# Two idle weight slots lent to the expert gather as row buffers, and U rows asked for one group ahead in layer 0

### What does this kernel compute?

```python
def peer_ffn(h, wq, subkeys, u, v):
    ...  # scores against the sub-keys; top 16 of 256 sums in each of 8 heads
    eidx = jnp.take_along_axis(cidx, pos, axis=-1)
    gate = jax.nn.softmax(top, axis=-1).astype(h.dtype)
    ...
    def block(args):                        # 128 tokens
        hk, ek, gk = args
        act = jax.nn.gelu(jnp.einsum('ted,td->te', u[ek], hk), approximate=False)
        return jnp.einsum('te,ted->td', gk * act, v[ek])
```

### What was edited?

The two slots of the ring are cut into eight pieces of 1024 floats: four more U buffers and four more V buffers. A row now takes the buffer that has been unused longest instead of the next in turn. The first groups of U (those asked for before the loop, now including the one asked for ahead) use only the own U buffers, and so do the last 12 (layer 0) or 16 (layer 1) U rows; the last 8 (10) V rows use only the own V buffers. SyncE starts the two weight tiles of the next stage only when the last row in a lent piece has been used. Layer 0 asks for U one group ahead, as layer 1 did.

```diff
 class Rings:
+    U_SPARE, V_SPARE = 4, 4
...
-ROW_RINGS = (Rings(6, 8, 0), Rings(8, 10, 1))
+ROW_RINGS = (Rings(6, 8, 1), Rings(8, 10, 1))
+
+class RowBuffers:
+    def __init__(self, signals, own, spare, count, first, last):
+        self.base = [sig.at(0) for sig in signals]
+        self.slot, self.before, self.round, used = [], [], [], [-1] * (own + spare)
+        for n in range(count):
+            wide = first <= n < last
+            s = min(range(own + spare if wide else own), key=lambda b: used[b])
+            self.slot.append(s)
+            self.before.append(used[s])
+            self.round.append(self.slot.count(s))
+            used[s] = n
+            signals[s].passed(16)
+        self.signals = signals
+        self.spare_until = max(used[own:], default=-1)
+
+    def landed(self, n):
+        s = self.slot[n]
+        return self.signals[s].sem, self.base[s] + 16 * self.round[n]
+
+    def groups_before(self, n):
+        return self.before[n] // GROUP + 1
...
 class Experts:
-        self.u_slots, self.v_slots, self.lead = rings.u, rings.v, rings.lead
+        self.v_slots, self.lead = rings.v + Rings.V_SPARE, rings.lead
...
+        count = self.total * GROUP
+        self.u = RowBuffers(m.u_in, rings.u, Rings.U_SPARE, count, (self.early + self.lead) * GROUP, count - 2 * rings.u)
+        self.v = RowBuffers(m.v_in, rings.v, Rings.V_SPARE, count, 0, count - rings.v)
...
     def ask_u(self, pool, g):
-        needed = max(self.u_dots_needed(g * GROUP + r) for r in range(GROUP))
+        needed = max(self.u.groups_before(g * GROUP + r) for r in range(GROUP))
...
     def ask_v(self, pool, v):
         m = self.m
-        if v * GROUP >= self.v_slots:
-            pool.wait_ge(m.v_weighed.sem, self.at(m.v_weighed, v - self.v_slots // GROUP + 1))
+        needed = max(self.v.groups_before(v * GROUP + r) for r in range(GROUP))
+        if needed:
+            pool.wait_ge(m.v_weighed.sem, self.at(m.v_weighed, needed))
...
+    def sync(self, sp):
+        m = self.m
+        m.load(sp, m.used)
+        sp.wait_ge(m.dots_done.sem, self.at(m.dots_done, self.u.spare_until // GROUP + 1))
+        sp.wait_ge(m.v_weighed.sem, self.at(m.v_weighed, self.v.spare_until // GROUP + 1))
+        m.load(sp, m.used + RING)
...
 def peer(m, A, layer, norm_streams):
         VROWS = [m.sb(ctx, f"v_rows_{b}", [P, D]) for b in range(rings.v)]
+        spare = [m.ring[:, n * D // TILE_W, n * D % TILE_W:n * D % TILE_W + D] for n in range(Rings.U_SPARE + Rings.V_SPARE)]
+        UROWS += spare[:Rings.U_SPARE]
+        VROWS += spare[Rings.U_SPARE:]
...
             @block.sync
             def _(sp):
-                m.load(sp, m.used + RING)
+                experts.sync(sp)
```

More of the change, by code:

```diff
@@ L1861, in ask_u @@
             n = g * GROUP + r
-            pool.indirect_dma_start(self.UROWS[self.u_slot(n)][:, :], None, m.dram["u"],
-                                    bass.IndirectOffsetOnAxis(ap=self.IDX[:, n:n + 1], axis=0)).then_inc(m.u_in[self.u_slot(n)].sem, 16)
+            pool.indirect_dma_start(self.UROWS[self.u.slot[n]][:, :], None, m.dram["u"],
+                                    bass.IndirectOffsetOnAxis(ap=self.IDX[:, n:n + 1], axis=0)).then_inc(m.u_in[self.u.slot[n]].sem, 16)
     def ask_v(self, pool, v):
         m = self.m
-        if v * GROUP >= self.v_slots:
-            pool.wait_ge(m.v_weighed.sem, self.at(m.v_weighed, v - self.v_slots // GROUP + 1))
+        needed = max(self.v.groups_before(v * GROUP + r) for r in range(GROUP))
+        if needed:
+            pool.wait_ge(m.v_weighed.sem, self.at(m.v_weighed, needed))
             pool.sem_inc(m.rows_asked.sem, 1)
@@ L1871, in ask_v @@
             n = v * GROUP + r
-            pool.indirect_dma_start(self.VROWS[n % self.v_slots][:, :], None, m.dram["v"],
-                                    bass.IndirectOffsetOnAxis(ap=self.IDX[:, n:n + 1], axis=0)).then_inc(m.v_in[n % self.v_slots].sem, 16)
+            pool.indirect_dma_start(self.VROWS[self.v.slot[n]][:, :], None, m.dram["v"],
+                                    bass.IndirectOffsetOnAxis(ap=self.IDX[:, n:n + 1], axis=0)).then_inc(m.v_in[self.v.slot[n]].sem, 16)
+    def sync(self, sp):
[4 more added lines that the diff above has]
+        m.load(sp, m.used + RING)
     def gpsimd(self, pool):
@@ L1897, in dots @@
             n = g * GROUP + r
-            rows = self.UROWS[self.u_slot(n)]
-            dve.wait_ge(*self.u_landed(n))
+            rows = self.UROWS[self.u.slot[n]]
+            dve.wait_ge(*self.u.landed(n))
             dve.tensor_tensor_reduce(rows[:, :], rows[:, :], self.rows(), 1.0, 0.0, ALU.mult, ALU.add,
@@ L2023, in weigh @@
         for r in range(GROUP):
-            pe.wait_ge(*self.v_landed(g * GROUP + r))
-            rows = self.VROWS[(g * GROUP + r) % self.v_slots]
+            pe.wait_ge(*self.v.landed(g * GROUP + r))
+            rows = self.VROWS[self.v.slot[g * GROUP + r]]
             for half in range(2):
@@ L3409, in program @@
         A.tmp8 = m.sb(early, "tmp", [P, 24])
-        m.u_in = [Signal(m, f"u_in_{b}") for b in range(max(r.u for r in ROW_RINGS))]
-        m.v_in = [Signal(m, f"v_in_{b}") for b in range(max(r.v for r in ROW_RINGS))]
+        m.u_in = [Signal(m, f"u_in_{b}") for b in range(max(r.u for r in ROW_RINGS) + Rings.U_SPARE)]
+        m.v_in = [Signal(m, f"v_in_{b}") for b in range(max(r.v for r in ROW_RINGS) + Rings.V_SPARE)]
         m.cond_clear = Signal(m, "cond_clear")
```

### What did one profiled run look like?

The page is one execution under the profiler, slowest core; times in us unless marked ns, Lnnn a source line. Parts: engine busy times, 40 slices in busy tenths (PEclk is TensorE's granted clock), DMA queues, the critical chain, the costliest instruction groups (busy, mean ns, idle before and its releaser), DMA issues. The chain is left out here.

```text
span 3817.5 us, 41336 instructions
## 1 busy us (share of the span) xinstructions
PE 3179.7 (83%) x13252; PEld 2046.0 (54%) x13252; DVE 2486.2 (65%) x5350; ACT 1366.3 (36%) x2928; POOL 1649.8 (43%) x1731
## 2 busy tenths in 40 slices
PE   6988888777777777777978777777799999999999
PEld 4866643333333333323767432232378888889788
DVE  4266566677667777664475767776477577675675
ACT  3255321122222212212564211212165565555664
POOL 0010357777777777775120677777600120000300
PEclk8999989999999999999999999999999999999999
DMA  5243399999999999997263999999945334555254
GB/s 209 88 177 144 126 362 417 419 419 413 410 412 417 410 409 409 417 414 311 101 231 121 385 418 417 418 417 418 388 145 197 141 132 178 186 191 192 89 179 152
DMA packets 247029, 1095.76 MB, mean 287 GB/s; under 512 B 27296, under 2 KB 30752, under 8 KB 227616
## 3 DMA queue, kind: packets, MB, share of 16 engines
q0 software_dynamic: 221184, 805.40, 52.2%
q1 hardware_dynamic: 25632, 287.73, 20.6%
HBM read 1091.98 MB, written 1.05 MB: 286 GB/s over the span
## 5 line engine op out<-in xcount | busy, mean ns | idle before, releaser
L2027 PE MATMUL ps<-v_rows,diagonal 128*128 128x512 f32 x3072 | 1441.7, 616 | 463.2 <-ACT diagonal L1955 266.8
L1900 DVE CUSTOM_DVE_ANT_0 u_rows<-u_rows,ps 128x1024 f32<-128x1024 f32 x768 | 935.7, 1221 | 565.6 <-DMA u_rows<-in_u,experts 548.9
L2027 PEld LDWEIGHTS ps<-v_rows,diagonal 128*128 128x128 f32 x3072 | 568.8, 194 | 1315.2 <-issue 812.1
L1862 POOL DMA_INDIRECT u_rows<-in_u,experts x768 | 729.1, 949 | 343.9 <-issue 233.6
L1872 POOL DMA_INDIRECT v_rows<-in_v,experts x768 | 727.3, 947 | 247.0 <-issue 217.4
L1946 ACT ACTIVATE hidden<-hidden 128x2 f32<-128x2 f32 x384 | 77.5, 203 | 1521.9 <-DVEq L1902 1521.9
L2775 PE MATMUL ps<-h_high_low,weights_high 128*128 128x512 f32 x1408 | 493.0, 395 | 5.9 <-DVE h_high_low L2630 5.9
L3198 DVE TENSOR_TENSOR weights_low<-ring,weights_high 128x1024 fp32r<-128x1024 f32 (+1 forms) x328 | 403.2, 1241 | 2.7 <-ACT weights_high L3191 2.5
L2776 PE MATMUL ps<-h_high_low,weights_low 128*128 128x256 f32 x1408 | 393.3, 279 | 0.0
L3191 ACT ACTIVATE weights_high<-ring 128x1024 fp32r<-128x1024 f32 (+1 forms) x328 | 338.9, 1034 | 100.1 <-PE ps L2776 57.5
L2775 PEld LDWEIGHTS ps<-h_high_low,weights_high 128*128 128x128 f32 x1408 | 264.6, 188 | 68.1 <-DVE h_high_low L2630 5.8
(11 more groups left out here) (350 smaller groups left out, 4045.2 us busy)
## 6 DMA issues: line engine op xcount, KB each, us to landing
ring<-in_ffn_gu SPq DMA_DIRECT2D x44, 2048.0 KB, 8.2
ring<-in_w_in SPq DMA_DIRECT2D x26, 2048.0 KB, 8.2
ring<-in_w_mod SPq DMA_DIRECT2D x24, 2048.0 KB, 9.3
ring<-in_ffn_down SPq DMA_DIRECT2D x32, 1408.0 KB, 6.1
ring<-in_peer_wq SPq DMA_DIRECT2D x8, 2048.0 KB, 8.1
u_rows<-in_u,experts POOLq DMA_INDIRECT x768, 9.9
v_rows<-in_v,experts POOLq DMA_INDIRECT x768, 10.0
ring<-in_w_out SPq DMA_DIRECT2D x4, 2048.0 KB, 9.3
```

The source lines that it names most:

```text
L1862: pool.indirect_dma_start(self.UROWS[self.u_slot(n)][:, :], None, m.dram["u"], bass.IndirectOffsetOnAxis(ap=self.IDX[:, n:n + 1], axis=0)) ...
L1900: dve.tensor_tensor_reduce(rows[:, :], rows[:, :], self.rows(), 1.0, 0.0, ALU.mult, ALU.add, self.HID[:, t % 2, s + r:s + r + 1])
L2027: mm = pe.matmul(self.A.ps[:, self.Y_BANK + half, :], self.DIAG[:, (g % DIAGONALS) * GROUP + r, :], rows[:, half * 512:(half + 1) * 512], ...
```

### How long did it take before?

| quantity | before |
|---|---|
| time, median of 3 runs | 3821.5 us (3819.2 to 3825.66) |
| profiled execution: time, span | 3819.52 us, 3817.5 us |
| busy over the span: PE, DVE, ACT, POOL | 83%, 65%, 36%, 43% |
| DMA traffic | 1095.76 MB, mean 287 GB/s |
| of it gathered rows (queue q0) | 805.40 MB, 221,184 packets |
| u_rows issues, v_rows issues | 768, 768 |
| an issue until its row has landed, median | 9.9 us, 10.0 us |
| DVE L1900 idle for a DMA of u_rows | 548.9 us |
| expert loop of layer 0, about | 520 to 1798 us |
| expert loop of layer 1, about | 2120 to 2773 us |

### What did the forecast say?

The prediction took both expert loops to be bound by the DMA engines. Its terms, 7 + 2 + 5 + 5 - 1 - 4 = 14 us less, gave 3807 us, in a range of 3796 to 3819.

### What happened to the run time?

Run time went up by 0.57%.

The changed kernel took 3845.2 us (median of 8 runs, 3842.1 to 3850.0) against 3822.9 us for the kernel before on the same chips (8 runs): ratio 1.0057, 95% interval 1.0046 to 1.0068. It is slower by some 22 us where 14 us less were forecast. Its profiled execution took 3838.3 us, with a span of 3836.4 us. The computation is the same, and so are the bytes: 1095.76 MB.

The account below looks back on a forecast made before the run.

Parts of the forecast that it names:

- the tiles at the ends: Both loops' ends: weight tiles share the engines with the last V rows; 1 us lost in layer 1, 4 in layer 0.
- The second step: Layer 0's loop: more buffers fill small holes, rate goes from 414 to 418 GB/s; 12 us at most, 7 counted.
- The third step: Loop heads: weight tiles no longer compete with U rows there; only the second of each pair counted, 5 us per layer.
- the dip at 540 us: Layer 0, 540 to 550 us: V's catch-up dips to 322 GB/s; four more V buffers recover about 2 us.
- The strongest rival: Both loops: 414 GB/s is the rows' rate, tiles delay last rows 10 us per layer; about 3830 us, no separate chance.

### Why was the prediction wrong?

The main cause of the loss is the place of the two weight tiles. In the changed kernel they start when the lent buffers are free, with rows still to come, and 4.2 MB of tiles share the DMA engines with both loops' last rows. With the tiles started only when the last U row of a layer had been used and four V rows were still to land, everything else as changed, the kernel took 3824.7 us and not 3845.2. The kernel before, with nothing but its tiles moved to the new points, took 3837.0 us against 3821.1.

**The step that failed: the tiles at the ends.** The prediction counted 1 us lost in layer 1, hidden by the 14 us of products that TensorE has left, and 4 us in layer 0. Measured from the dot product of U row 240 of 256 to the layer's y, layer 1's end grew by 9.9 us; measured from row 490 of 512 on, layer 0's grew by 12.4, of which some 4 are those of asking for U a group ahead, which alone made this stretch 3.8 us longer.

TensorE's last 14 us of products begin when the last U row has been used, and the last V rows land while they run. So they hide nothing that holds up a U row, and of a late V row only as much as it has in hand. In layer 1 of the kernel before the last V row landed at 2767.15 us, and TensorE came to its group at about 2769.2 us (an estimate, 2758.70 plus three quarters of 13.97): 2 us in hand, not 14. In the changed kernel 10 U rows and 18 V rows of layer 1 had not landed when the tiles started, and the last U row was used 46.2 us after row 240, against 36.3: the whole 9.9 us. In layer 0 all U rows had landed. All V rows had been asked for as well, the last at 1779.43 us, but eight had not landed when the tiles started at 1781.41. The last of them landed 71.1 us after row 490 was used, against 58.6 before and 61.4 with U a group ahead alone. A row that has been asked for is not safe from a load that starts later; one that has landed is.

The prediction put the start four to five groups before the end. In layer 0 it was four. In layer 1 it was nine: the kernel waits for V group 119 of 128, the last that used a lent buffer. TensorE in the changed kernel, at its hole in layer 1:

```profile
2742.81 3.67 PE L2046 MATMUL ps<-v_rows,diagonal 128*128 128x512 f32 x8 [1.33 <-DMA v_rows<-in_v,experts]
2756.97 9.75 PE L2046 MATMUL ps<-v_rows,diagonal 128*128 128x512 f32 x16 [10.49 <-DMA v_rows<-in_v,experts]
```

The products end at 2746.5 us, and the next ones wait 10.5 us for rows that share the engines with tiles started at 2741.55 us. The products of two groups then take 9.75 us, where one took 3.67 before: the granted clock was 0.50 (1.2 of 2.4 GHz) when they began, after TensorE had stood idle from 2746.5 us:

```profile
2750.00:2755.00 5.00, 0.00 (x0) 0.00 (x0) 1.39 (x3) 0.79 (x3) 1.88 (x2) 0.50 1.06 447
2755.00:2760.00 5.00, 3.03 (x4) 1.51 (x5) 0.02 (x1) 0.00 (x0) 1.89 (x3) 0.50 0.95 392
```

**The second step: more buffers would raise the rate, 7 us.** They did not; they cost. In layer 0's loop the DMA engines went from 414 to 416 GB/s, yet 430 U rows took 1097.2 us against 1093.8, and 220 rows of layer 1 took 560.8 against 558.5. An average below the best window was read as holes that buffers can fill, and as time that filling them would save. The holes were there, and they were filled: cut into 40 slices, the stretch of 700 to 1700 us has eight slices under 410 GB/s before, down to 383, and one (407) in the changed kernel. But the median slice fell from 418 to 416 GB/s, and the rows did not land sooner. What the buffers did was to let more rows be under way: in layer 0's loop a row landed 20 us after its issue, against 10 us before. In the changed kernel, issues of 700 to 1700 us with their number and the median us to landing (`ring` are the lent buffers):

```profile
v_rows<-in_v,experts POOLq DMA_INDIRECT x264, 20.0
u_rows<-in_u,experts POOLq DMA_INDIRECT x237, 20.1
ring<-in_u,experts POOLq DMA_INDIRECT x159, 20.0
ring<-in_v,experts POOLq DMA_INDIRECT x132, 20.2
```

and in the kernel before, the same stretch:

```profile
u_rows<-in_u,experts POOLq DMA_INDIRECT x394, 10.2
v_rows<-in_v,experts POOLq DMA_INDIRECT x394, 10.3
```

Twice the wait at the same pace (792 issues against 788) is a longer queue, no faster one. The windows of the changed kernel where GpSimd waited 9.35 us for an own U buffer show what the queue consisted of:

```profile
1740.00:1742.00 2.00, 1.10 (x3) 0.19 (x1) 1.96 (x3) 0.00 (x0) 0.00 (x0) 1.00 0.15 61
1742.00:1744.00 2.00, 1.56 (x4) 0.87 (x5) 0.47 (x3) 0.79 (x3) 0.86 (x1) 1.00 0.08 31
...
1742.50:1744.50 2.00, 2.00 (x5) 0.97 (x6) 0.09 (x1) 0.66 (x3) 1.05 (x2) 1.00 0.06 25
```

The DMA engines fall to 25 GB/s, but TensorE and VectorE keep their step of 5 us, with rows that were asked for some 20 us before and land now. A share of 0.06 is one engine of 16 at work. The trace does not name the engines, but its packets bear this out: from 1742.5 us until the next rows start at 1744.8 the 4 KB packets come one at a time, back to back, each 159 to 165 ns long, with a packet of 4 bytes after every eighth (1743.09 and 1744.36 us, 1.27 us apart). A row landed at 1743.56 and the next at 1744.83 us, also 1.27 apart, and four rows at that pace are the loop's step of 5 us. So in this window one engine, behind the others, sets the pace at which rows land, while the others wait. That it is so all through the loop, and that the larger buffers only let the others run further ahead, is inferred from this window and not shown. That the hole costs nothing is shown apart from this: with U in the lent buffers to its last row and the tiles late it was gone, and the time stayed at 3824.7 us. The Trainium skill, page "DMA: Bandwidth & Descriptors", section "Why a DMA increments its semaphore by 16 and not by 1", says that the up to 16 engines of one transfer finish independently and that only the full count means that the data has landed. These windows agree with that, at 0.06 to 0.15.

Lent buffers and asking for U a group ahead together cost 7 to 8 us, of which the latter alone cost about 2 (3823.3 us against 3821.1). The middles are 0.2 to 0.4% slower with lent buffers: all four kernels that had them show it, and the four without do not. It is not that the 16 engines together moved less. Between row 60 and row 490 of layer 0 they moved 456.3 MB against 452.6, and 430 rows of U and 430 of V landed in either kernel. The 3.7 MB more went into rows that had not landed in full at row 490, of which seven more had been asked for. Why the engine that sets the pace is slower stays open: no run separates the longer queue from the place of the buffers.

**The third step: the heads, 10 us back.** With the tiles gone from where the first U rows of a layer are fetched, 5 us were to come back in each layer. That was right. The move alone made the heads 6.7 and 2.2 us shorter, 9 in all. In the changed kernel it was 6.2 and 2.4. The 2 us hoped for in the dip at 540 us were not there, since GpSimd, in its group ahead, came to the ask that needs the expert numbers of the next two heads 4.84 us before VectorE had them:

```profile
544.24 0.94 POOL L1872 DMA_INDIRECT ring<-in_u,experts  x1 [4.84 <-DVEq L1760]
```

**The strongest rival.** The way to the other side that the prediction named has the right mechanism, tiles that hold up the last rows by their whole 10 us in each layer, and with 414 GB/s as the rate that these rows get. Its 3830 us do not follow from its own terms: 10 us lost in each layer and nothing gained at the heads are 3841.5 us, and 3830 comes out only if the heads' 10 us are counted back. The 3841.5 lie 4 us under the measured 3845.2 in part by luck, for the heads did give back 8 to 9 us, and the cost of lent buffers and of asking for U a group ahead, which it left out, stood against that. The range ended at 3819 us, although this way was priced above it: the belief in a hidden tail was too strong for one that no row had shown.

The account: moving the tiles cost 15.8 us on the kernel before, and lent buffers and the group ahead 8.2 on top (3845.2 - 3837.0). These add up to the whole by the way they are formed, and are no check of it (24 against 22.3 us measured, since the kernel before took 3821.1 us in one session and 3822.9 in the other). A check is that the tiles' place is worth the same with and without lent buffers: 20.5 us (3845.2 - 3824.7) and 19.4 (3837.0 - 3817.5).

### What carries over to other kernels?

When a load is moved into a stage that the DMA engines bound, ask where it stands relative to the last transfer that the stage waits for. Here a load of 4.2 MB that started with four rows to land cost a wait of 0.55 us, hidden behind the work that was left (with the tiles there and nothing else changed, the kernel before gained 5.6 us). Started with 8 to 28 rows to land, it cost 8 to 12 us in a layer, about its whole time. What counts is which rows have landed, not which have been asked for, and the time that the consumer has in hand for the last of them, not all the work that it has left. And more buffers help only a loop that waits for buffers: where the landing time doubles with the pace unchanged, as here, there was nothing to win, and a hole in the average rate is not proof of lost time.

### What did the runs show of the hardware that was not expected?

- With the engines' share at 0.06 to 0.15 and 25 to 61 GB/s for 4 us, rows went on landing at the loop's pace, one every 1.27 us. The busy share of the DMA engines hides which of them the transfer waits for.
- In layer 0's loop, whose mean rate rose from 413.8 to 415.9 GB/s with the lent buffers, rows landed 0.3% more slowly (430 U rows in 1097.2 us against 1093.8).
- Of two queues with work, the tiles' queue took 2.88 MB in 12 us and the rows' queue 2.32 MB, and the rows' landing time went from 14.8 to 24.8 us. In layer 0 eight V rows that had been asked for before the tiles landed after their start, the last of them 21.5 us after its issue; with the tiles 3.6 us later all but the last took 11.7 to 11.8 us.
